# The first layer's output projection tile by tile, with tile 0's norm, turn and split inside tile 1's pass, four upper parts in a slot of the weight ring, and the gate's silu before a split

## The chip, the cores and the metric

One Trainium2 chip, the kernel on one of its cores. The metric is the time of one execution on the device in microseconds (us), from the profiler of the hardware. TensorE multiplies matrices, VectorE and ScalarE work elementwise, GpSimd does small leftovers, SyncE issues most loads from device memory.

## The reference, cut to what matters

Two decoder layers on 256 tokens of width 1024. The part around the change is the end of layer 0's mixer, the residual add, and the norm in front of its feed-forward network:

```python
h = h + even_mixer(rmsnorm(h, ln_mix_e[i]), ...)
h = h + swiglu(rmsnorm(h, ln_ffn_e[i]), ffn_w_gate[i], ffn_w_up[i], ffn_w_down[i])

def even_mixer(...):
    ...
    o_gla = rmsnorm(o_gla, gla_out_norm).reshape(B, T, GLA_HEADS * GLA_DV) * jax.nn.silu(g_out)
    ...
    mixed = jnp.concatenate([o_gla, o_swa], axis=-1)
    return mixed.astype(xn.dtype) @ w_out
```

Layer 1 is a second mixer and a mixture of 8 experts, two for each token.

## The kernel before

**Tiles.** The 256 tokens are two tiles of 128 rows (`tt`, tile 0 and tile 1). A weight matrix is cut into slabs of 512 columns of 1024 rows (2 MB), which SyncE loads into the seven slots of `ring`; a slab's slot is `place(n)`. A slab is used in four quarters. The quarters of the whole program are numbered; `OUT0_Q` = 20 is the first of layer 0's output projection (two slabs, eight quarters), `FFN_Q` = 28 the first of the feed-forward network.

**Two parts for a factor.** Each factor of a product is split into an upper part (rounded to the matmul's type) and a lower part (the rest). A quarter's upper part is made by ScalarE (`upper_part`, L1387) in a small buffer, its lower part by VectorE (`lower_part`, L1792) in place in the ring. The activations are split likewise (`xhi`, `xlo`). A product is three matmuls: upper with lower, lower with upper, upper with upper. The four buffers `fhi` lie on top of `pr`, where the projected values of the mixer are, so they can be filled only when these have been used; ScalarE waits for that on `lin_out_done` and `gated_ready`.

**Order.** Each engine has its own program, written out by hand, and they meet at counting semaphores; an instruction that waits holds up all behind it on its engine. Each quarter that TensorE has used counts up `parts_used`, and that frees the buffer of its upper part for the fourth quarter behind it, and with the last quarter of a slab the ring slot for SyncE.

**Around the change**, in order of time: the input projection in slabs (`project0`, L739 to L741), with the attention's small matmuls between its quarters; on ScalarE the gate's silus (L1453, two of 128x512, one for each tile), the softplus and the exponentials. GpSimd multiplies the gate by a gain (L2363), released by the silus. Then the linear attention's values (L1008, L1011), their squares on ScalarE (L1478), the normalisation and the gate on VectorE (L1951), the turn of the mix to columns (`turn_mix`, eight transposes for each tile, L759), its split (L1417, L1810), and the output projection `out_projection0` (L814 to L816): each quarter for both tiles in turn, 96 matmuls. VectorE adds the result to `h` (L1831); ScalarE sums its squares (L1318), GpSimd takes the power (L2341), VectorE scales the rows (L1671), TensorE turns them (`turn_input`, L719), VectorE multiplies by the norm's gain (L1679), ScalarE and VectorE split (L1395, L1799), and the feed-forward starts (L901 to L903), gate slab 0, up slab 0, gate slab 1 and so on. It needs both tiles for every matmul, the first half of the 1024 rows first. `keep_busy` (L711) issues matmuls whose result nobody reads.

SyncE's loads go in the order of the slabs (L489). The first two of the feed-forward go to slots 0 and 1, where the attention's probabilities lie, and wait for the turned mix:

```python
if n in (L0_FFN, L0_FFN + 1):
    sp.wait_ge(mixT_done, 4)
```

Of the kernel before, what the change touches and what calls it, by code (L numbers as in the profile page):

```python
# [14 lines left out]
P = 128  # L15
T = 256
TT = T // P
D = 1024
# [141 lines left out]
def build(nc, x, pos, consts, expert_consts, rowv, colv, w):  # L160
    with ExitStack() as ctx:
# [12 lines left out]
        def line(name, over=0):  # L174

            gap = (over - here()) % 512
            if gap:
# [233 lines left out]
        first_tile_done = sem("first_tile_done")  # L411
        out1_done = sem("out1_done")
# [72 lines left out]
        def _(sp):  # L485
# [202 lines left out]
        def upper(n):  # L688

            slot, kind, j, _ = QUARTERS[n]  # L690
            if kind == "in":
                c = in_width(slot, j)
                return pstage[n % 4][:, 0:2 * c].rearrange("p (k c) -> p k c", k=2)
            if OUT1_Q <= n < OUT1_Q + 4:
                return pstage[n - OUT1_Q][:, :].rearrange("p (k c) -> p k c", k=2)
# [5 lines left out]
        def _(pe):  # L701
# [61 lines left out]
            def out_projection1():  # L763

                for tt in range(TT):
                    for n in range(OUT1_Q, OUT1_Q + 8):
                        _, _, s, i = QUARTERS[n]
                        if s == 0 and i % 2 == 0:
                            pe.wait_ge(xlo_ready, 16 + 2 * tt + 1 + i // 2)
# [11 lines left out]
                        elif i == 3:  # L781
                            last.then_inc(out1_done, 1)
# [4 lines left out]
                        if (tt, s, i) == (1, 1, 2):  # L787
# [11 lines left out]

            def out_projection0():  # L800
                turn_mix(0, 1)
                keep_busy(ps[2], 6)
                n0 = OUT0_Q
                for n in range(n0, n0 + 8):
                    slot, _, s, i = QUARTERS[n]
                    if s == 0 and i % 2 == 0:
                        pe.wait_ge(xlo_ready, 4 + 3 + i // 2)
                    pe.wait_ge(lower_ready, n + 1)
                    w_hi, w_lo = upper(n), quarter(n, True)
                    for tt in range(TT):  # L810
                        bank = ps[2 * s + tt][:, :]
                        for k in range(2):
                            a, b = (v[:, 2 * i + k, tt * P:(tt + 1) * P] for v in (xhi, xlo))
                            mm(bank, a, w_hi[:, k, :], start=(i == k == 0), stop=False)  # L814
                            mm(bank, a, w_lo[:, k, :], start=False, stop=False)
                            last = mm(bank, b, w_hi[:, k, :], start=False, stop=(2 * i + k == KC - 1))  # L816
                        if (s, i, tt) == (1, 3, 0):
                            last.then_inc(first_tile_done, 1)
                    last.then_inc(parts_used, 1)
# [324 lines left out]
            out_projection1()  # L1144
# [148 lines left out]
        def _(act):  # L1293
# [19 lines left out]
            def sums_of_squares(k, rows_=None):  # L1313
                for tt in range(TT):
# [61 lines left out]
            def upper_part(n):  # L1376
# [6 lines left out]
                if n >= OUT1_Q + 4:  # L1383
# [65 lines left out]
            upper_parts(IN0_Q + 17, 1)  # L1449

            act.wait_ge(proj_out, 6)
            for tt in range(TT):
                A(pr[:, tt, GOUT:GOUT + 512], pr[:, tt, GOUT:GOUT + 512], ACT.Silu).then_inc(silu_ready, 1)  # L1453
            act.wait_ge(z_ready, 1)
# [19 lines left out]
            copy_probs(1)  # L1474
# [1026 lines left out]
```

## Time and profile before

| what | us |
|---|---|
| median of three runs | 1481.88 (1479.61 to 1482.49) |
| the profiled execution | 1481.21 |
| its span, from the first to the last instruction | 1479.0 |
| TensorE busy | 1428.7 (97% of the span) |
| VectorE busy | 1187.3 (80%) |
| ScalarE busy | 1018.6 (69%) |

The share of TensorE's busy time is an average: the last 969 us of the span are the experts, and the change lies in the first 150. TensorE's matmuls are pipelined, so the durations of neighbours overlap; the distance of their starts is their price. The granted clock of TensorE is 1.00 at 2.4 GHz and 0.50 at 1.2 GHz.

### The profile page before, as it was taken

What the parts mean: (1) busy time and instruction counts of PE and PEld (TensorE: products, weight loads), DVE (VectorE), ACT (ScalarE), POOL (GpSimd) and SP (SyncE); (2) the same over time, 40 slices, a digit from 0 to 9 for tenths busy, and PEclk for the clock granted to TensorE, in tenths of its full rate; (3) what the DMA queues carried; (4) which work ended last, traced back from release to release, by engine and by line L of the source; (5) the groups of instructions that cost most, each with busy time, mean ns of one, the idle gap of its engine ahead of it and who ended that gap; (6) DMA issues with size and microseconds to landing.
All of it is one profiled execution on the core that took longest, in us unless ns stands there. A gap on an engine that the chain in (4) does not pass through costs nothing.

```text
span 1479.0 us, 20370 instructions
## 1 busy us (share of the span) xinstructions
PE 1428.7 (97%) x7378; PEld 1198.4 (81%) x7379; DVE 1187.3 (80%) x1381; ACT 1018.6 (69%) x1273; POOL 51.0 (3%) x39
## 2 busy tenths in 40 slices
PE   7888999999999899999999999999999999999997
PEld 6676999988877688878888888888888888888885
DVE  5636555556767599989999999999999999999996
ACT  5634444435435387877887888888788888788885
POOL 0200000000111000000000000000000000000000
PEclk9999999999999999999999999999999999999999
DMA  9019453456202999999999999999999999999971
GB/s 364 33 58 374 154 205 121 143 175 212 100 8 92 414 360 382 360 341 375 382 352 409 376 340 411 386 349 389 387 374 362 400 380 344 401 386 339 410 292 16
DMA packets 186718, 434.75 MB, mean 294 GB/s; under 512 B 5520, under 2 KB 13856, under 8 KB 186656
## 3 DMA queue, kind: packets, MB, share of 16 engines
q1 hardware_dynamic: 182736, 425.61, 76.7%
q0 software_dynamic: 2160, 7.87, 2.2%
q8 instruction: 39, 0.64, 0.2%
q10 hardware_dynamic: 1760, 0.45, 0.1%
q14 instruction: 23, 0.19, 0.0%
HBM read 427.62 MB, written 6.29 MB: 293 GB/s over the span
## 4 chain that ended last, share of the span: by engine, by line
PE 90%; DVE 5%; ACT 3%; issue 1%; POOL 1%; DMA 0%; POOLq 0%; SPq 0%; ACTq 0%; DVEq 0%
PE ps L1205 21%; PE ps L1207 21%; PE ps L1206 21%; PE ps L901 3%; PE ps L903 3%; PE ps L902 3%; PE ps L739 2%; PE ps L741 2%; PE ps L740 2%; PE ps L1223 2%; PE ps L886 1%; PE ps L887 1%; PE ps L885 1%; PE ps L1043 1%; POOL sm L2341 1%
## 5 line engine op out<-in xcount | busy, mean ns | idle before, releaser
L2243 DVE TENSOR_TENSOR wlo<-ring,whi 128x1024 fp32r<-128x1024 f32 x672 | 811.9, 1224 | 61.9 <-ACT whi L1568 13.0
L1568 ACT ACTIVATE whi<-ring 128x1024 fp32r<-128x1024 f32 x672 | 711.5, 1062 | 171.8 <-PE ps L1207 171.6
L1205 PE MATMUL ps<-whi,xehi 128*128 128x512 f32 x896 | 354.9, 396 | 2.9 <-DVE wlo L2243 1.5
L1207 PE MATMUL ps<-wlo,xehi 128*128 128x512 f32 x896 | 350.0, 391 | 0.0
L1206 PE MATMUL ps<-whi,xelo 128*128 128x512 f32 x896 | 349.7, 390 | 0.0
L1205 PEld LDWEIGHTS ps<-whi,xehi 128*128 128x128 f32 x896 | 168.6, 188 | 37.5 <-DVE wlo L2243 1.6
L1207 PEld LDWEIGHTS ps<-wlo,xehi 128*128 128x128 f32 x896 | 168.6, 188 | 36.4
L1206 PEld LDWEIGHTS ps<-whi,xelo 128*128 128x128 f32 x896 | 168.8, 188 | 33.5
L1792 DVE TENSOR_TENSOR flo<-ring,fhi 128x1024 fp32r<-128x1024 f32 x78 | 95.2, 1225 | 92.1 <-ACT fhi L1387 92.1
L1205 PE MATMUL ps<-whi,ehhi 128*128 128x512 f32 x384 | 151.6, 395 | 0.0
L1207 PE MATMUL ps<-wlo,ehhi 128*128 128x512 f32 x384 | 149.6, 390 | 0.0
L1206 PE MATMUL ps<-whi,ehlo 128*128 128x512 f32 x384 | 149.5, 389 | 0.0
L1387 ACT ACTIVATE fhi<-ring 128x1024 fp32r<-128x1024 f32 x78 | 81.9, 1057 | 75.1 <-PE ps L903 35.7
L901 PE MATMUL ps<-xhi,fhi 128*128 128x256 f32 x352 | 99.8, 284 | 2.4 <-DVE xlo L1799 2.4
L903 PE MATMUL ps<-xhi,flo 128*128 128x256 f32 x352 | 99.6, 283 | 0.0
L902 PE MATMUL ps<-xlo,fhi 128*128 128x256 f32 x352 | 99.6, 283 | 0.0
L1207 PEld LDWEIGHTS ps<-wlo,ehhi 128*128 128x128 f32 x384 | 72.1, 188 | 15.3
L1206 PEld LDWEIGHTS ps<-whi,ehlo 128*128 128x128 f32 x384 | 72.2, 188 | 14.4
L1205 PEld LDWEIGHTS ps<-whi,ehhi 128*128 128x128 f32 x384 | 72.1, 188 | 14.3
L739 PE MATMUL ps<-pstage,xhi 128*128 128x512 f32 (+2 forms) x176 | 69.0, 392 | 12.0 <-DVE flo L1792 7.8
L1792 DVE TENSOR_TENSOR flo<-ring,pstage 128x1024 fp32r<-128x1024 f32 (+2 forms) x48 | 54.0, 1160 | 30.1 <-ACT pstage L1387 29.2
L901 PEld LDWEIGHTS ps<-xhi,fhi 128*128 128x128 f32 x352 | 67.5, 192 | 3.0 <-DVE xlo L1799 2.8
(336 smaller groups left out, 1648.0 us busy)
## 6 DMA issues: line engine op xcount, KB each, us to landing
ring<-exp_w_gate_dram SPq DMA_DIRECT2D x56, 2048.0 KB, 9.5
ring<-exp_w_up_dram SPq DMA_DIRECT2D x56, 2048.0 KB, 9.4
ring<-exp_w_down_dram SPq DMA_DIRECT2D x56, 2048.0 KB, 9.3
ring<-ffn_w_gate_dram SPq DMA_DIRECT2D x5, 2048.0 KB, 8.7
ring<-ffn_w_up_dram SPq DMA_DIRECT2D x5, 2048.0 KB, 12.1
ring<-ffn_w_down_dram SPq DMA_DIRECT2D x5, 2048.0 KB, 7.7
ring<-w_in_o_dram SPq DMA_DIRECT2D x5, 2048.0 KB, 7.5
ring<-w_in_e_dram SPq DMA_DIRECT2D x3, 2048.0 KB, 19.2
```

What stands on the lines that cost most here:

```text
L739: mm(bank, a, w_hi[:, k, :], start=(q == k == 0), stop=False)
L740: mm(bank, a, w_lo[:, k, :], start=False, stop=False)
L901: mm(bank, whi_[:, k, :], xhi[:, k, :], start=(k == 0), stop=False)
L902: mm(bank, whi_[:, k, :], xlo[:, k, :], start=False, stop=False)
L903: last = mm(bank, wlo_[:, k, :], xhi[:, k, :], start=False, stop=(k == KC - 1))
L1205: mm(bank, hi, whi[:, q, cols], start=start, stop=False)
L1206: mm(bank, lo, whi[:, q, cols], start=False, stop=False)
L1207: return mm(bank, hi, wlo[:, q, cols], start=False, stop=stop)
L1387: A(upper(n), quarter(n, False), ACT.Copy).then_inc(upper_ready, 1)
L1568: A(whi[:, q, :], ring[:, place(n), q * 1024:(q + 1) * 1024], ACT.Copy).then_inc(whi_ready, 1)
L1792: V.tensor_tensor(quarter(n, True), quarter(n, False), upper(n), ALU.subtract).then_inc(lower_ready, 1)
L2243: V.tensor_tensor(wlo[:, q, :], ring[:, place(MOE + r), q * 1024:(q + 1) * 1024], whi[:, q, :].bitcast(F32), ALU.subtract).then_inc(wlo_re ...
```

## The change

The output projection of layer 0 takes the function that layer 1's had, now with a parameter: all eight quarters for tile 0, then all eight for tile 1. Tile 1's mix is turned behind tile 0's second quarter, the normed tile 0 is turned behind tile 1's fourth. VectorE adds, norms and splits each tile by itself, and GpSimd takes a power for each. The upper parts of the first slab's four quarters get buffers of their own, `hold0`, in the ring slot of the feed-forward's third slab, whose load then waits until they are used; so they can be made before the attention's values are out. On ScalarE the silus move ahead of the split of quarter 17. The numbers of dummy matmuls change: 6 and 19 before, 9 and 7 now.

```diff
+        hold0 = [nc.alloc_sbuf_tensor_at(f"hold0_{i}", [P, 1024], F32R, offset=ring_at + 16384 * place(L0_FFN + 2) + 4096 * i)
+                 for i in range(4)]
...
                 if n in (L0_FFN, L0_FFN + 1):
                     sp.wait_ge(mixT_done, 4)
+                elif n == L0_FFN + 2:
+                    sp.wait_ge(parts_used, OUT0_Q + 4)
...
-            def out_projection1():
-
+            def out_projection(layer):
+
+                n0, x0, done = ((OUT0_Q, 4, out0_done), (OUT1_Q, 16, out1_done))[layer]
                 for tt in range(TT):
-                    for n in range(OUT1_Q, OUT1_Q + 8):
+                    for n in range(n0, n0 + 8):
...
                         if (tt, s, i) == (0, 0, 1):
-                            turn_mix(1, 1)
-                        if (tt, s, i) == (1, 1, 0):
+                            turn_mix(layer, 1)
+                        if layer == 0 and (tt, s, i) == (1, 0, 3):
+                            turn_input(xn, {0: (xn_ready, 1)})
+                        if layer == 1 and (tt, s, i) == (1, 1, 0):
                             turn_input(h, {0: (h_ready, 6)})
...
-            out_projection0()
-            keep_busy(ps[7], 19)
-            turn_input(xn, {0: (xn_ready, 1), 1: (xn_ready, 2)})
-            pe.wait_ge(xlo_ready, 10)
+            out_projection(0)
+            keep_busy(ps[7], 9)
+            turn_input(xn, {1: (xn_ready, 2)})
+            keep_busy(ps[3], 7)
+            pe.wait_ge(xlo_ready, 11)
             feed_forward()
...
             copy_turned(0, [(4, 0), (5, 512), (6, 1024)])
+            act.wait_ge(proj_out, 6)
+            for tt in range(TT):
+                A(pr[:, tt, GOUT:GOUT + 512], pr[:, tt, GOUT:GOUT + 512], ACT.Silu).then_inc(silu_ready, 1)
             upper_parts(IN0_Q + 17, 1)
 
-            act.wait_ge(proj_out, 6)
-            for tt in range(TT):
-                A(pr[:, tt, GOUT:GOUT + 512], pr[:, tt, GOUT:GOUT + 512], ACT.Silu).then_inc(silu_ready, 1)
...
             copy_probs(1)
+            upper_parts(OUT0_Q, 4)
             for tt in range(TT):
                 act.wait_ge(lin_out_done, tt + 1)
...
-            upper_parts(OUT0_Q, 2)
             upper_mix(0, 0)
-            act.wait_ge(gated_ready, 2)
-            upper_parts(OUT0_Q + 2, 2)
+            upper_parts(OUT0_Q + 4, 2)
             upper_mix(0, 1)
-            for n in range(OUT0_Q + 4, FFN_Q + 2):
-                upper_part(n)
-            act.wait_ge(h_ready, 4)
-            sums_of_squares(1)
-            for n in range(FFN_Q + 2, FFN_Q + 4):
-                upper_part(n)
-            upper_x(xT_ready, 4)
+            upper_parts(OUT0_Q + 6, 2)
+            sums_of_squares(1, (2, 4), (0,))
+            upper_x(xT_ready, 4, (0,))
+            upper_parts(FFN_Q, 2)
+            sums_of_squares(1, (2, 4), (1,))
+            upper_parts(FFN_Q + 2, 2)
+            upper_x(xT_ready, 4, (1,))
...
             divide(1)
+            lower_parts(OUT0_Q, 3)
             dve.wait_ge(lin_sq_ready, 2)
...
-            output_projection(0, OUT0_Q, 4, 2)
-            dve.wait_ge(h_ready, 4)
-            input_rms(1)
-            scale_rows(1)
-            split_turned_input(1, 8, x32, xlo)
+            lower_mix(0, 4, 0)
+            lower_parts(OUT0_Q + 3, 2)
+            lower_mix(0, 4, 1)
+            lower_parts(OUT0_Q + 5, 3)
...
+            add_output0(0, 0)
+            add_output0(0, 1)
+            turned_input1(0)
+            add_output0(1, 0)
+            lower_parts(FFN_Q, 2)
+            add_output0(1, 1)
+            turned_input1(1)
...
-            rsqrts(rstd[:, 2:4])
+            rsqrts(rstd[:, 2:3])
+            rsqrts(rstd[:, 3:4])
```

`add_output0(tt, s)` adds one bank to half a tile of `h` once that bank's pass is done; `turned_input1(tt)` takes the mean, scales, multiplies the turned banks by the gain and makes the lower halves, for one tile.

Three places where the instructions stand otherwise. First ScalarE in the middle of the input projection, before (`pstage` are the buffers of the input projection's upper parts; L1349 copies turned heads, L1453 is the silu, L1455 the exponential of the softplus):

```order
L1387 ACTIVATE pstage_53<-ring 128x1024 [waits parts_used,slot_full4]
L1349 ACTIVATE ring<-ps 128x512 [waits head_T_done] x3
L1387 ACTIVATE pstage_54<-ring 128x1024 [waits parts_used,slot_full4]
L1453 ACT_TABLE_LOAD
L1453 ACTIVATE pr<-pr 128x512 [waits proj_out]
L1453 ACTIVATE pr<-pr 128x512
L1455 ACT_TABLE_LOAD
L1455 ACTIVATE ws<-ws 128x512 [waits z_ready]
```

and now (with the line numbers of the changed kernel, where the split is L1379 and the silu L1443):

```order
L1379 ACTIVATE pstage_53<-ring 128x1024 [waits parts_used,slot_full4]
L1339 ACTIVATE ring<-ps 128x512 [waits head_T_done] x3
L1443 ACT_TABLE_LOAD
L1443 ACTIVATE pr<-pr 128x512 [waits proj_out]
L1443 ACTIVATE pr<-pr 128x512
L1379 ACTIVATE pstage_54<-ring 128x1024 [waits parts_used,slot_full4]
L1447 ACT_TABLE_LOAD
L1447 ACTIVATE ws<-ws 128x512 [waits z_ready]
```

The table load and the two silus moved ahead of one split, which waits for TensorE. Second, VectorE between the attention's last division and the output projection, before (L1692 is the mean, L1951 the gate, L1776 the softmax values):

```order
L1768 RECIPROCAL sm<-sm 128x8 [waits dve_steps]
L1692 TENSOR_SCALAR sm<-sm 128x8 [waits lin_sq_ready,dve_steps]
L1951 SCALAR_TENSOR_TENSOR xn<-ps,sm,pr 128x128 [waits gain_done,rsqrt_ready]
L1776 TENSOR_TENSOR xn<-ps,sm 128x512 [waits pv_done]
L1792 TENSOR_TENSOR flo_62<-ring,fhi_49 128x1024 [waits upper_ready]
L1810 TENSOR_TENSOR xlo<-ps,xhi 128x4x128 [waits xhi_ready] x2
L1792 TENSOR_TENSOR flo_62<-ring,fhi_50 128x1024 [waits upper_ready]
L1810 TENSOR_TENSOR xlo<-ps,xhi 128x4x128 [waits xhi_ready] x2
L1792 TENSOR_TENSOR flo_62<-ring,fhi_51 128x1024 [waits upper_ready]
```

and now (the lower part is L1783, the mean L1683, the lower mix L1801):

```order
L1759 RECIPROCAL sm<-sm 128x8 [waits dve_steps]
L1783 TENSOR_TENSOR flo_66<-ring,hold_0_57 128x1024 [waits upper_ready,dve_steps]
L1783 TENSOR_TENSOR flo_66<-ring,hold_1_58 128x1024 [waits upper_ready]
L1783 TENSOR_TENSOR flo_66<-ring,hold_2_59 128x1024 [waits upper_ready]
L1683 TENSOR_SCALAR sm<-sm 128x8 [waits lin_sq_ready]
L1923 SCALAR_TENSOR_TENSOR xn<-ps,sm,pr 128x128 [waits gain_done,rsqrt_ready]
L1767 TENSOR_TENSOR xn<-ps,sm 128x512 [waits pv_done]
L1801 TENSOR_TENSOR xlo<-ps,xhi 128x4x128 [waits xhi_ready] x2
L1783 TENSOR_TENSOR flo_66<-ring,hold_3_60 128x1024 [waits upper_ready]
L1783 TENSOR_TENSOR flo_67<-ring,fhi_49 128x1024 [waits upper_ready]
L1801 TENSOR_TENSOR xlo<-ps,xhi 128x4x128 [waits xhi_ready] x2
L1783 TENSOR_TENSOR flo_67<-ring,fhi_50 128x1024 [waits upper_ready]
```

Three lower parts stand ahead of the normalisation, and tile 0's lower mix follows the values at once. Third, TensorE at the end of the output projection, before (L711 are the dummies, L719 the turns):

```order
L816 MATMUL ps<-fhi_52,xlo 128x512
L711 MATMUL ps<-mbf,idb 128x512 x19
L719 MATMUL ps<-con,xn 128x128 [waits xn_ready]
L719 MATMUL ps<-con,xn 128x128 x7
L719 MATMUL ps<-con,xn 128x128 [waits xn_ready]
L719 MATMUL ps<-con,xn 128x128 x7
L901 MATMUL ps<-xhi,fhi_49 128x256 [waits lower_ready,xlo_ready]
```

and now:

```order
L786 MATMUL ps<-fhi_52,xlo 128x512
L718 MATMUL ps<-mbf,idb 128x512 x9
L726 MATMUL ps<-con,xn 128x128 [waits xn_ready]
L726 MATMUL ps<-con,xn 128x128 x7
L718 MATMUL ps<-mbf,idb 128x512 x7
L890 MATMUL ps<-xhi,fhi_49 128x256 [waits lower_ready,xlo_ready]
```

One of the two turns is gone from behind the pass; it stands four quarters earlier.

## Rows read from the trace of the kernel before

**Rows 1.** The page, the chain that ended last: share of the span by engine.
```profile
PE 90%; DVE 5%; ACT 3%; issue 1%; POOL 1%; DMA 0%; POOLq 0%; SPq 0%; ACTq 0%; DVEq 0%
```

**Rows 2.** Stretches: length; busy PE, PEld, DVE, ACT, POOL (instructions); clock; DMA share, GB/s.
```profile
68.00:74.00 6.00, 6.00 (x19) 4.73 (x20) 3.37 (x6) 1.70 (x5) 1.25 (x1) 0.55 0.00 0
98.00:105.00 7.00, 7.00 (x60) 6.61 (x60) 1.06 (x3) 1.14 (x8) 0.00 (x0) 0.56 0.00 0
115.30:137.20 21.90, 21.90 (x97) 17.95 (x98) 12.02 (x12) 6.36 (x6) 0.00 (x0) 1.00 1.05 410
...
146.00:148.00 2.00, 1.69 (x12) 1.49 (x12) 1.90 (x4) 1.22 (x2) 0.00 (x0) 1.00 1.05 410
...
510.00:1479.00 969.00, 956.57 (x4352) 788.11 (x4350) 891.45 (x899) 779.40 (x853) 22.35 (x15) 1.00 0.96 358
```

**Rows 3.** TensorE's timeline: start, length, instruction, count, in brackets idling before it.
```profile
67.94 0.79 PE L739 MATMUL ps<-pstage,xhi 128*128 128x512 f32 x1 [3.85 <-ACT pr L1327]
...
97.90 1.12 PE L852 MATMUL ps<-con,ring 128*128 128x128 f32 x4 [2.61 <-DVE ring L1758]
...
115.27 0.50 PE L814 MATMUL ps<-fhi,xhi 128*128 128x512 f32 x1 [1.61 <-DVE xlo L1810]
...
142.16 1.97 PE L719 MATMUL ps<-con,xn 128*128 128x128 f32 x16 [0.72 <-DVE xn L1671]
146.18 0.39 PE L901 MATMUL ps<-xhi,fhi 128*128 128x256 f32 x1 [2.06 <-DVE xlo L1799]
...
148.18 0.39 PE L901 MATMUL ps<-xhi,fhi 128*128 128x256 f32 x1 [0.30 <-DVE xlo L1799]
```

**Rows 4.** ScalarE's timeline, 49 to 58 us.
```profile
49.81 1.56 ACT L1349 ACTIVATE ring<-ps 128x512 f32<-128x512 f32 x3
53.12 1.06 ACT L1387 ACTIVATE pstage<-ring 128x1024 fp32r<-128x1024 f32 x1 [1.76 <-PE ps L741]
54.19 1.28 ACT L1453 ACT_TABLE_LOAD   x1
55.49 1.15 ACT L1453 ACTIVATE pr<-pr 128x512 f32<-128x512 f32 x2
...
57.95 0.63 ACT L1455 ACTIVATE ws<-ws 128x512 f32<-128x512 f32 x1
```

**Rows 5.** VectorE's timeline: the input of the exponential, and one instruction at two places.
```profile
54.84 0.69 DVE L1899 SCALAR_TENSOR_TENSOR ws<-ws 128x512 f32<-128x512 f32 x1
...
57.90 1.20 DVE L1748 SCALAR_TENSOR_TENSOR sm<-sm,row 128x8 f32<-128x8 f32 x1
...
87.07 0.17 DVE L1748 SCALAR_TENSOR_TENSOR sm<-sm,row 128x8 f32<-128x8 f32 x1
```

**Rows 6.** GpSimd's timeline: the products of the gate with its gain.
```profile
56.20 2.88 POOL L2363 TENSOR_TENSOR pr<-pr,row 128x512 f32<-128x512 f32 x2 [13.43 <-ACT pr L1453]
```

**Rows 7.** VectorE's timeline, 106 to 148 us.
```profile
106.47 0.17 DVE L1692 TENSOR_SCALAR sm<-sm 128x8 f32<-128x8 f32 x1 [6.29 <-ACT ws L1478]
...
111.07 1.22 DVE L1792 TENSOR_TENSOR flo<-ring,fhi 128x1024 fp32r<-128x1024 f32 x1
112.20 1.28 DVE L1810 TENSOR_TENSOR xlo<-ps,xhi 128x512 fp32r<-128x512 f32 x2
...
142.85 1.89 DVE L1679 TENSOR_TENSOR qkT<-ps,col 128x512 f32<-128x512 f32 x3
...
146.65 1.47 DVE L1799 TENSOR_TENSOR xlo<-qkT,xhi 128x512 fp32r<-128x512 f32 x2
```

**Rows 8.** ScalarE's timeline, 102 to 146 us.
```profile
102.66 0.28 ACT L1478 ACTIVATE ws<-ps 128x128 f32<-128x128 f32 x1 [6.74 <-PE ps L1011]
...
110.27 1.09 ACT L1417 ACTIVATE xhi<-ps 128x512 fp32r<-128x512 f32 x2 [2.01 <-PE ps L759]
...
138.08 1.06 ACT L1318 ACTIVATE xn<-h 128x1024 f32<-128x1024 f32 x1 [5.04 <-DVE h L1831]
...
143.58 1.83 ACT L1395 ACTIVATE xhi<-qkT 128x512 fp32r<-128x512 f32 x3 [1.42 <-DVE qkT L1679]
```

More of the change, by code:

```diff
@@ L411, in build @@
         first_tile_done = sem("first_tile_done")
+        out0_done = sem("out0_done")
         out1_done = sem("out1_done")
@@ L693, in upper @@
                 return pstage[n % 4][:, 0:2 * c].rearrange("p (k c) -> p k c", k=2)
+            if OUT0_Q <= n < OUT0_Q + 4:
+                return hold0[n - OUT0_Q][:, :].rearrange("p (k c) -> p k c", k=2)
             if OUT1_Q <= n < OUT1_Q + 4:
@@ L781, in out_projection1 @@
                         elif i == 3:
-                            last.then_inc(out1_done, 1)
+                            last.then_inc(done, 1)
                         if (tt, s, i) == (0, 0, 1):
-                            turn_mix(1, 1)
-                        if (tt, s, i) == (1, 1, 0):
+                            turn_mix(layer, 1)
+                        if layer == 0 and (tt, s, i) == (1, 0, 3):
+                            turn_input(xn, {0: (xn_ready, 1)})
+                        if layer == 1 and (tt, s, i) == (1, 1, 0):
                             turn_input(h, {0: (h_ready, 6)})
-                        if (tt, s, i) == (1, 1, 2):
+                        if layer == 1 and (tt, s, i) == (1, 1, 2):
                             route(0)
@@ L798, in route @@
                     last.then_inc(router_done, 1)
[L800 to L809, printed above, removed]
-                    for tt in range(TT):
[L811 to L819, printed above, removed]
             def scores(n):
@@ L1311, in _, with sums_of_squares @@
             act.dma_start(rw[:, :, :], rows(w["router_w"][0])).then_inc(late_in, 16)
-            def sums_of_squares(k, rows_=None):
-                for tt in range(TT):
+            def sums_of_squares(k, rows_=None, tiles=range(TT)):
+                for tt in tiles:
                     c = TT * k + tt
@@ L1382, in upper_part @@
                     act.wait_ge(slot_full[place(slot)], 16 * fills(slot))
-                if n >= OUT1_Q + 4:
+                if OUT0_Q + 4 <= n < OUT0_Q + 8:
+                    act.wait_ge(gated_ready, 2)
+                elif n >= OUT1_Q + 4:
                     act.wait_ge(gated_ready, 4)
@@ L1811, in lower_mix @@
                                     ALU.subtract).then_inc(xlo_ready, 1)
-            def output_projection(layer, n0, x0, follow):
-                lower_part(n0)
-                lower_mix(layer, x0, 0)
-                lower_part(n0 + 1)
-                lower_mix(layer, x0, 1)
-                for n in range(n0 + 2, n0 + 8):
-                    lower_part(n)
-                for u in range(4):
-                    s, tt = u // 2, u % 2
-                    if u == 2:
-                        for n in range(n0 + 8, n0 + 8 + follow):
-                            lower_part(n)
-                    if u == 2:
-                        dve.wait_ge(first_tile_done, 2 * layer + 1)
-                    else:
-                        dve.wait_ge(parts_used, n0 + 4 * s + 4)
-                    hs = h[:, tt, s * 512:(s + 1) * 512]
-                    V.tensor_tensor(hs, hs, ps[u][:, :], ALU.add).then_inc(h_ready, 1)
             def feed_forward():
@@ L1954, in _, with add_output0, turned_input1 @@
             take_values(1)
-            output_projection(0, OUT0_Q, 4, 2)
-            dve.wait_ge(h_ready, 4)
-            input_rms(1)
-            scale_rows(1)
-            split_turned_input(1, 8, x32, xlo)
+            lower_mix(0, 4, 0)
+            lower_parts(OUT0_Q + 3, 2)
+            lower_mix(0, 4, 1)
+            lower_parts(OUT0_Q + 5, 3)
+            def add_output0(tt, s):
+                if tt == 0:
+                    dve.wait_ge(out0_done, s + 1)
+                else:
+                    dve.wait_ge(parts_used, OUT0_Q + 4 * s + 4)
+                hs = h[:, tt, s * 512:(s + 1) * 512]
+                V.tensor_tensor(hs, hs, ps[2 * s + tt][:, :], ALU.add).then_inc(h_ready, 1)
+            def turned_input1(tt):
+                dve.wait_ge(sumsq_ready, TT + tt + 1)
+                rsqrt_mean(rstd[:, TT + tt:TT + tt + 1], ssq[:, TT + tt:TT + tt + 1], D)
+                V.tensor_scalar(xn[:, tt, :], h[:, tt, :], rstd[:, TT + tt:TT + tt + 1], None, ALU.mult).then_inc(xn_ready, 1)
+                copy_turned_input(1, x32, ((tt, 0), (tt, 1)))
+                lower_x(8, ((tt, 0), (tt, 1)))
+            add_output0(0, 0)
[5 more added lines that the diff above has]
+            turned_input1(1)
             for n in range(FFN_Q + 2, FFN_Q + 4):
```

10 lines of the change are left out of this document (5 added, 5 removed).

## The prediction, as it was made

> **What bounds the kernel now.** The chain of work that ended last is TensorE's for 90% of the span [rows 1], so first ask where TensorE is not working. The table of stretches [rows 2] says: hardly anywhere after 510 us (956.57 of 969 us busy), and not in the output projection either, busy for all 21.90 us. What can be won lies in front of and behind that pass, and in the two stretches with a granted clock of 0.55 and 0.56, half speed for most of their length.
>
> TensorE's timeline [rows 3] gives the waits with what ended them. At 67.94 it takes up the last slab of the input projection after 3.85 us of idling, released by a ScalarE copy. At 115.27 it starts the output projection, released by VectorE's lower halves of the mix (L1810). The pass ends at 115.27 + 21.90 = 137.17; then come 19 dummy matmuls, the turn of the normed input at 142.16, and the feed-forward at 146.18 and, for its second half, 148.18. Each of these steps feeds the next. TensorE hardly waits later, and what it waits for then hangs on its own progress, so what is won by 148.18 should reach the end.
>
> **The silus.** ScalarE's timeline [rows 4]: its turned copies end at 49.81 + 1.56 = 51.37, it idles 1.76 us for the slot of quarter 17, splits it at 53.12, loads a table (1.28), does both silus (1.15), loads another and starts the exponential at 57.95. From there the chain of waits stays on ScalarE to the copy that releases TensorE at 67.94. With the silus ahead of the split, table load and silus fill the idle stretch and run 51.37 to 53.82; the split, whose slot was free at 53.12, runs to 54.88, the table load to 56.16. The exponential could start 57.95 - 56.17 = 1.78 us earlier, if its input is there. That input is VectorE's L1899, at 54.84 for 0.69, done at 55.53 [rows 5].
>
> But the silus release GpSimd's gain multiplications, two in 2.88 us from 56.20 [rows 6]. In that stretch VectorE's L1748 took 1.20 us at 57.90; the same instruction took 0.17 at 87.07 [rows 5]. It ended at 59.10, GpSimd at 59.08: it waited GpSimd out. GpSimd's two products would now start at 53.36 (2.84 us earlier, like the silus) and end by 56.24. L1899, which reads SBUF twice as L1748 does, then sits in their middle and ends when they have ended plus most of its own time: I put that at 56.0 + 0.6 = 56.6, since the first product of the 2.88, too, may have waited for a VectorE instruction. The gain is 57.95 - 56.6 = 1.35. Bounds: 1.78 if VectorE isn't held up, 1.1 if the products take all their 2.88 again; I take 1.35, since L1748 is the nearest row. The maxima behind L1899 lose nothing: before, it was they that waited GpSimd out.
>
> The Trainium skill says why it speaks against moving the silus ("SBUF — State Buffer", section "Who interferes with whom"): a VectorE instruction with two SBUF inputs and a GpSimd instruction that reads SBUF exclude each other for a whole instruction. By that rule the term is 1.35, without it 1.78; L1748's 1.20 us agrees with it.
>
> The clock is the second half of this term. After the 3.85 us of idling, 68 to 74 us ran at 0.55 [rows 2, 3]; at full clock its work would take 6.00 x 0.55 = 3.3 us, so half speed costs 2.7. The idle time becomes 3.85 - 1.35 = 2.5, as TensorE's own work in front hardly moves. Nearest rows: 2.06 us of idling before 146.18 left 146 to 148 at 1.00; 2.61 us before 97.90 was followed by 0.56 in 98 to 105 [rows 2, 3]. Bounds of this part: 0 to 2.7. 2.5 is nearest to 2.61: I take 0.
>
> **The output projection starts earlier.** Before, VectorE did: split of quarter 20 at 111.07, tile 0's lower mix at 112.20 (two in 1.28), split of quarter 21, tile 1's lower mix, and only tile 1's first released TensorE at 115.27 [rows 3, 7]. Now the first three lower parts are made before the normalisation, and the four upper ones too. Cover: ScalarE idles 6.74 us before 102.66, and four splits at 1.06 (as at 53.12) fit [rows 4, 8]; VectorE idles 6.29 us before 106.47, and three splits at 1.22 fit [rows 7]. Without cover they would cost 4.2 and 3.7 us. Tile 0's upper mix is there in time (ScalarE 110.27, two in 1.09), so the lower mix runs at 111.07 and TensorE starts at 111.07 + 0.7 = 111.78: 3.49 earlier. The six dummy matmuls that went away lay in idle time.
>
> **The pass.** Its 96 matmuls remain, 21.90 us, 1.37 for each of the now 16 quarters [rows 2]. Two turns of eight transposes move into it, together as long as the sixteen at 142.16, 1.97 [rows 3]: tile 1's mix behind quarter 1, the normed tile 0 in the middle of tile 1's pass. So it takes 23.87 and ends at 135.65, 1.52 earlier. The first turn's time was in front of the pass before, the second's behind it.
>
> Does the pass starve? In tile 0's pass, quarters 5 to 7 start at 111.78 + 0.98 + 5 x 1.37 = 119.6, 121.0 and 122.3. VectorE first makes tile 1's lower mix: the turn ends at 111.78 + 2 x 1.37 + 0.98 = 115.5, an upper half takes 0.55, the two lower halves 1.28, so 117.3; then the three lower parts at 1.22 are there at 118.5, 119.7 and 120.9 [rows 7, 8], 1.1 to 1.4 us early. The turn in tile 1's pass is reached at 123.7 + 4 x 1.37 = 129.2; tile 0's sums are complete at 123.7, and the chain from there to a normed tile, 3.93 by the next paragraph, ends at 127.6, 1.6 us early. I cost both at nothing; each microsecond beyond these covers would be paid in full.
>
> **Behind the pass** only tile 1 is left. Before, the end of the pass to the turn took 142.16 - 137.17 = 4.99, with two squares; one square less (1.06 at 138.08) makes 3.93: turn at 139.58. The small steps in between, VectorE's mean and GpSimd's power, are done once per tile now; the 3.93 keeps the price they had for both. From the turn: 0.69 to the first multiplied bank (142.85), 0.73 to its upper half (143.58), which takes 0.61 (three in 1.83), 0.73 for the lower half (two in 1.47) [rows 3, 7, 8]; 2.8 in all, feed-forward at 142.4. Its first half took at most 148.18 - 146.18 - 0.30 = 1.7, and the second lower half comes 0.7 behind the first, so the second half starts at 144.1 where it started at 148.18: 4.1 earlier. That is 3.49 from the start, less 1.97 for the turns, and 2.6 from the tail. The 16 dummies that are left lie in waits.
>
> SyncE's two first loads of the feed-forward now wait for the turn of tile 1's mix inside the pass, 115.5, and before for the same turn ahead of it. The first is due when tile 1's fifth quarter frees a buffer for ScalarE's split, 131.5: 16 us for a 2 MB slab that takes 5.1 us at 410 GB/s [rows 2].
>
> **Sum.** 1.35 + 0 + 4.1 = 5.5 us. The profiled execution took 1481.21 us (span 1479.0 and 2.2 around it): 1475.7. It lay 0.7 below the median of the three runs, 1481.88, which I count in the range. About 0.2%, 3 us, is what a measurement of this kernel can tell from no change.
>
> **Rivals.** (A) The forecast, 1475.7, likeliest between 1474.6 and 1477.0: 0.55.
>
> (B) The clock stays up after the shortened idle stretch: 2.7 more, 1473.0. For it: idling of 2.06 did no harm. Against it: 2.61 did. 0.22. The Trainium skill ("TensorE: Matmul & The Clock Gate", Part 1) says that the same kernel can show different numbers of slow matmuls from run to run; with one traced execution, no row here shows that.
>
> (C) The pass starves: VectorE's in-order queue puts tile 1's lower mix ahead of the lower parts of quarters 5 to 7, and the turn of tile 0 stands in TensorE's queue ahead of four quarters. If these come 2 to 4 us beyond their covers, 1477.7 to 1479.7. For it: the covers are only 1.1 to 1.6. Against it: they rest on rows of the same instructions. 0.12.
>
> (D) The clock falls at the new gap before the last turn: nine dummies at 0.23 end at 137.7, the turn comes at 139.6. If it falls, up to 2.7 is lost, 1478.4. 1.9 us of idling is below the 2.06 that did no harm. 0.07.
>
> (E) Slower: the ring slot that holds the four upper parts. SyncE's in-order queue now stops at the feed-forward's third slab until tile 1's fourth quarter is done, 129.2, with four more loads behind it. At 5.1 us that slab lands near 136. ScalarE wants its first tile when TensorE has done five quarters of the feed-forward, 142.4 + 5 x 3 = 157, two halves of 1.5 to 1.7 to a quarter. Every microsecond of landing after 157 costs one; slower than before from about 163 on. The lead of 20 us speaks against it. 0.04.
>
> **Range and chances.** A and B are faster by more than 3 us (0.77), most of C and D too: faster 0.85, same 0.11, slower 0.04. The range takes in B below and C and D above: 1472.0 to 1478.8.
>
> **What would show it.** The exponential 1.35 earlier and L1899 stretched to about 1.7 us; TensorE idling 2.5 us instead of 3.85 before the last slab, and half speed after it or not (B); the output projection starting 0.7 us after VectorE's values of the second tile are out, where it started 4.2 us after them (111.07 to 115.27); both tiles' passes without a gap (C); 8.4 us from the end of the pass to the feed-forward's second half instead of 11.0 (D); no wait on a slab (E). The forecast is wrong if the splits that moved ahead of the normalisation delay it, or if a new wait opens in the pass.

## The result, and the profile after

The first comparison gave 1470.59 us, the median of seven executions (1470.43 to 1475.88), against 1480.11 for the kernel before: ratio 0.9939, 95% interval 0.993 to 0.9949. The forecast, 1475.7, had the direction right and the size too small; the result lies 1.4 below the low end of its range. Two later comparisons of the same two kernels, told below, gave medians of 1475.33 and 1471.76 for the changed one, and that spread turned out to be the matter.

The page after, its span, the busy time of each engine, and the chain that ended last (as [rows 1]):

```profile
span 1468.5 us, 20349 instructions
...
PE 1423.3 (97%) x7365; PEld 1195.7 (81%) x7370; DVE 1187.0 (81%) x1382; ACT 1017.9 (69%) x1273; POOL 51.1 (3%) x40
...
PE 91%; DVE 4%; ACT 2%; issue 1%; POOL 1%; DMA 0%; POOLq 0%; SPq 0%; ACTq 0%; DVEq 0%
```

The profiled execution took 1470.73 us; its span is 10.5 shorter than before. TensorE's share of the chain is 91% where it was 90%. TensorE's timeline after, the rows that answer to [rows 3] (start, length, instruction, in brackets the idling before it):

```profile
66.24 0.79 PE L746 MATMUL ps<-pstage,xhi 128*128 128x512 f32 x1 [2.55 <-ACT pr L1317]
...
95.21 0.66 PE L841 MATMUL ps<-con,ring 128*128 128x128 f32 x4 [2.61 <-DVE ring L1749]
...
103.82 1.09 PE L766 MATMUL ps<-con,xn 128*128 128x128 f32 x8 [0.60 <-DVE xn L1923]
106.05 0.50 PE L784 MATMUL ps<-hold,xhi 128*128 128x512 f32 x1 [1.13 <-DVE xlo L1801]
...
129.96 1.89 PE L718 MATMUL ps<-mbf,idb 128*128 128x512 bf16 x8
133.46 0.77 PE L726 MATMUL ps<-con,xn 128*128 128x128 f32 x5 [1.61 <-DVE xn L1945]
...
136.29 0.39 PE L890 MATMUL ps<-xhi,fhi 128*128 128x256 f32 x1 [0.22 <-DVE xlo L1790]
...
137.82 0.28 PE L890 MATMUL ps<-xhi,fhi 128*128 128x256 f32 x1
```

The last row is the feed-forward's second half, which no longer waits. Of the nine dummies behind the pass the first has no row here: the pass's last matmul starts at 129.50 and the weight load of the first dummy at 129.73, so the pass ends at 129.73 and not at 129.96. The stretches after, as [rows 2] (length; busy PE, PEld, DVE, ACT, POOL; clock; DMA share, GB/s):

```profile
66.24:69.64 3.40, 3.40 (x8) 2.72 (x9) 2.08 (x4) 1.67 (x4) 0.00 (x0) 0.50 0.00 0
68.00:74.00 6.00, 6.00 (x28) 4.94 (x28) 2.86 (x6) 2.17 (x5) 1.39 (x1) 0.86 0.00 0
95.20:102.00 6.80, 6.79 (x83) 6.45 (x84) 4.73 (x7) 4.09 (x18) 1.03 (x1) 1.00 0.01 2
...
106.05:129.96 23.91, 23.84 (x112) 19.72 (x114) 15.17 (x20) 8.85 (x12) 0.55 (x1) 1.00 0.69 253
136.30:138.30 2.00, 2.00 (x17) 2.00 (x17) 2.00 (x3) 1.11 (x1) 0.00 (x0) 1.00 1.01 418
```

Both half-speed stretches of the first layer have changed. The one behind the last slab's start lasted 3.4 us, where 68 to 74 had stood at 0.55 [rows 2]; the one behind the attention's second turn is gone, though TensorE had idled the same 2.61 us ahead of it [rows 3].

Going from mark to mark on TensorE's timeline gives the span's 10.5 us: 0.23 lay ahead of everything (the slab that started at 45.77 now starts at 45.54). The way to the last slab is 1.47 shorter, from there to the attention's second turn 0.99, from that to the turn of the mix 3.07 (109.58 less 97.90 against 103.82 less 95.21), from there to the feed-forward's first half 4.13, and the second half's start gains 0.47 more. Another 0.13 lies between it and the second layer; from the slab there that starts at 384.80 before and at 374.31 now, both kernels take 1094.2 us to the end. The parts that the forecast worked out are thus 1.47 where it had 1.35, and 4.60 where it had 4.1. The 4.06 between them are the clock, which it had put at 0.

### The profile page after: what moved, and what is told of

Read it like the earlier page. It is cut to its first block, busy times and chain, and to the rows that moved or that the text cites. A ratio compares the mean times of both kernels' runs of the same rounds, so it can differ in the third digit from the quotient of the medians.

```text
span 1468.5 us, 20349 instructions
## 1 busy us (share of the span) xinstructions
PE 1423.3 (97%) x7365; PEld 1195.7 (81%) x7370; DVE 1187.0 (81%) x1382; ACT 1017.9 (69%) x1273; POOL 51.1 (3%) x40
## 3 DMA queue, kind: packets, MB, share of 16 engines
HBM read 427.62 MB, written 6.29 MB: 295 GB/s over the span
## 4 chain that ended last, share of the span: by engine, by line
PE 91%; DVE 4%; ACT 2%; issue 1%; POOL 1%; DMA 0%; POOLq 0%; SPq 0%; ACTq 0%; DVEq 0%
PE ps L1195 21%; PE ps L1197 21%; PE ps L1196 21%; PE ps L890 3%; PE ps L891 3%; PE ps L892 3%; PE ps L746 2%; PE ps L1213 2%; PE ps L747 2%; PE ps L748 2%; PE ps L874 1%; PE ps L876 1%; PE ps L875 1%; PE ps L784 1%; PE ps L786 1%; PE ps L785 1%
## 5 line engine op out<-in xcount | busy, mean ns | idle before, releaser
L1783 DVE TENSOR_TENSOR flo<-ring,fhi 128x1024 fp32r<-128x1024 f32 x74 | 90.1, 1224 | 85.3 <-ACT fhi L1379 85.3
L1379 ACT ACTIVATE fhi<-ring 128x1024 fp32r<-128x1024 f32 x74 | 77.7, 1057 | 63.0 <-PE ps L892 35.7
L1783 DVE TENSOR_TENSOR flo<-ring,pstage 128x1024 fp32r<-128x1024 f32 (+2 forms) x48 | 54.0, 1159 | 29.9 <-ACT pstage L1379 28.9
L1379 ACT ACTIVATE pstage<-ring 128x1024 fp32r<-128x1024 f32 (+2 forms) x48 | 46.0, 989 | 32.8 <-PE ps L748 27.4
```

What stands on the lines that cost most here:

```text
L1379: A(upper(n), quarter(n, False), ACT.Copy).then_inc(upper_ready, 1)
L1783: V.tensor_tensor(quarter(n, True), quarter(n, False), upper(n), ALU.subtract).then_inc(lower_ready, 1)
```

## The experiments

One table stands for all the traces. Each number is the distance between two starts on TensorE's timeline, in us: A from the slab at 45.5 to the last slab, B to the attention's second turn, C to the first turn of the mix, D to the output projection, E to the feed-forward, F to a slab of the second layer's input projection, the one at 384.80 in the kernel before (the expectations call these two slabs the first ones). "Half" is the time at a granted clock of 0.50 from A to F.

| kernel | A | B | C | D | E | F | half |
|---|---|---|---|---|---|---|---|
| before | 22.17 | 29.96 | 11.68 | 5.69 | 30.91 | 238.62 | 13.7 |
| before_again | 22.20 | 29.96 | 10.02 | 5.69 | 30.94 | 239.51 | 13.7 |
| silu_only | 20.72 | 30.27 | 10.17 | 5.69 | 30.94 | 239.53 | 13.7 |
| outproj_only | 22.17 | 29.56 | 11.38 | 2.23 | 30.24 | 238.04 | 13.7 |
| before_busy2 | 22.20 | 30.02 | 8.69 | 5.69 | 30.96 | 238.58 | 6.8 |
| before_busy12 | 22.20 | 27.40 | 8.69 | 5.69 | 30.92 | 239.60 | 3.4 |
| after | 20.70 | 28.97 | 8.61 | 2.23 | 30.24 | 238.02 | 3.4 |
| after_again | 20.73 | 28.97 | 11.41 | 2.23 | 30.24 | 238.03 | 10.2 |
| after_third | 20.72 | 28.87 | 8.62 | 2.23 | 30.27 | 238.03 | 6.8 |
| after_busy12 | 20.73 | 27.40 | 8.62 | 2.22 | 31.81 | 238.03 | 3.4 |
| after_busy123_gain | 20.33 | 27.46 | 8.62 | 2.23 | 30.28 | 238.06 | 0 |
| after_late_splits | 20.71 | 30.26 | 10.20 | 5.64 | 32.32 | 238.05 | 17.1 |
| late_splits_busy | 20.72 | 29.01 | 8.68 | 5.63 | 30.26 | 238.04 | 6.8 |

**Each part alone.** First the kernel before with the silus moved, and the changed kernel with them put back:

```diff
             copy_turned(0, [(4, 0), (5, 512), (6, 1024)])
-            upper_parts(IN0_Q + 17, 1)
             act.wait_ge(proj_out, 6)
...
+            upper_parts(IN0_Q + 17, 1)
```

> The kernel before with only the silus ahead of the split. Theory 1, the excess over the forecast (some 4 us) came from TensorE's clock in front of the output projection, because the silus shifted that stretch in time: TensorE takes up the last slab 1.5 earlier, the half-speed stretch behind it is about half as long (1.0 more), and the clock does not fall in the idle 2.6 us of the attention's second turn (3.0 more): 5 to 6 us faster than before. Theory 2, the excess belongs to the tile-by-tile output projection: 1.4 to 1.5 faster.

> The changed kernel with the silus back behind the split, so that all up to the attention's values stands as in the kernel before. Theory 1: the clock falls at both places as before, and 4.1 to 4.3 us are gained. Theory 2: 7 to 8 us.

Measured: 1478.83 us against 1480.58, ratio 0.9985 (0.9976 to 0.9994), and 1476.63, ratio 0.9975 (0.9966 to 0.9984). In the table each part changes its own columns, and no others but by half speed: the silus A by 1.47, the output projection D by 3.46, E by 0.7 and F by 0.6. The medians give 1.8 and 4.0, 5.7 together, about the forecast. So neither part alone brings the missing microseconds, and neither theory, which each put them on one part, holds; both kernels still show 13.7 us of half speed.

**The clock held up in the kernel before.** Dummy matmuls keep TensorE at work in the gap of the attention's second turn (`before_busy2`), and in the last slab's gap as well:

```diff
+                        if g == 5:
+                            keep_busy(ps[0], 8)
                         if g >= 2:
...
+            keep_busy(ps[1], 11)
             pe.wait_ge(proj_out, 8)
```

> The kernel before with 8 dummy matmuls in the idle 2.6 us of the attention's second turn and nothing else. Theory 1: the clock stays at 1.00 from 98 to 105, 3.0 us faster than before. Theory 2, half speed there costs nothing on the path: 0.

> The same and 11 dummy matmuls in the idle 3.85 us ahead of the last slab of the input projection. Theory 1: both half-speed stretches go, 5.7 us faster than before (3.0 and 2.7). Theory 2: 0.

Measured: 1478.88, ratio 0.999 (0.9981 to 0.9999), and 1477.37, ratio 0.9979 (0.997 to 0.9988). In both traces the stretches aimed at are gone, as theory 1 had it, but the medians gained 1.7 and 3.2 where it had 3.0 and 5.7. The stretches of `before_busy12`, two of them those of [rows 2]:

```profile
68.00:74.00 6.00, 6.00 (x31) 5.04 (x31) 4.12 (x9) 2.27 (x5) 1.38 (x1) 1.00 0.00 0
98.00:105.00 7.00, 6.32 (x65) 5.77 (x61) 2.45 (x10) 4.39 (x19) 1.64 (x1) 1.00 0.01 2
141.40:144.80 3.40, 3.40 (x17) 3.30 (x16) 3.22 (x4) 1.61 (x2) 0.00 (x0) 0.50 0.89 346
```

So matmuls that compute nothing took 3.2 us off the median, more than half of the forecast for the whole change. B fell from 29.96 to 27.40 and C from 11.68 to 8.69: the two half-speed stretches of before were worth 2.6 and 3.0. Of these 5.6, part came back: the clock fell at a new place, behind the start of the feed-forward, where F is 1.0 longer. In the same trace the way from there to the end is 1.6 longer as well (1095.8 against 1094.2).

**The same kernels traced again.** Both without any edit:

> The kernel before, unchanged, for a second trace of it. Theory 1 (the kernel decides where TensorE's granted clock falls): half-speed stretches again at about 67 and 97 us, each some 7 us long, and the span again 1479.0 us within 0.3. Theory 2 (where the clock falls differs from execution to execution of one kernel): the first layer's stretches lie elsewhere, or one of the two is missing, and the span differs by about 1.7 us for each 3.4 us of half speed more or less.

> The changed kernel, unchanged, for a second trace and more executions of it. Theory 1: one half-speed stretch of 3.4 us from about 66 us, none at 95 us, the steps at the same places within 0.3 us, and most executions at 1470.4 to 1470.6 us at a mean granted clock of 0.992 to 0.993. Theory 2: the stretch at 95 us comes back in this trace or another one stands somewhere in the first 150 us, and the median lies between 1472 and 1476 us at a mean clock of 0.989 to 0.991; the output projection still starts 3.5 us sooner after the attention's turns than in the kernel before.

Measured: 1480.47 against 1480.58 for itself, ratio 0.9998 (0.9989 to 1.0007); and for the changed kernel 1475.33 (1472.41 to 1475.82), ratio 0.9958 (0.9945 to 0.9971). The profiled execution of `after_again` took 1475.79. Its timeline and two of its stretches:

```profile
67.03 0.50 PE L746 MATMUL ps<-pstage,xhi 128*128 128x512 f32 x1 [2.55 <-ACT pr L1317]
...
96.00 1.11 PE L841 MATMUL ps<-con,ring 128*128 128x128 f32 x4 [2.60 <-DVE ring L1749]
...
109.64 0.50 PE L784 MATMUL ps<-hold,xhi 128*128 128x512 f32 x1 [1.14 <-DVE xlo L1801]
```

```profile
96.00:103.00 7.00, 7.00 (x60) 6.52 (x60) 4.56 (x6) 2.95 (x10) 0.00 (x0) 0.58 0.00 0
109.64:133.55 23.91, 23.84 (x113) 19.71 (x115) 15.17 (x20) 8.85 (x12) 0.55 (x1) 1.00 0.69 254
```

This is the changed kernel with the stretch at the second turn back: the idling ahead of it is the same (2.60, 2.61 in the first trace), the granted clock 0.58 here and 1.00 there, and C is 2.80 longer. A, D, E and F agree within 0.03. The second trace of before shows the same thing from the other side: 98 to 105 stood at 0.78 and not at 0.56, and a new half-speed stretch lies behind the start of the feed-forward:

```profile
98.00:105.00 7.00, 6.82 (x71) 6.32 (x72) 1.18 (x4) 2.29 (x17) 0.00 (x0) 0.78 0.01 2
145.40:148.90 3.50, 3.50 (x19) 3.50 (x18) 3.40 (x4) 1.92 (x2) 0.00 (x0) 0.51 0.97 378
```

Theory 1 of these two, that the kernel decides where the clock falls, is refuted. The Trainium skill ("TensorE: Matmul & The Clock Gate", Part 1) says that one kernel can show different numbers of slow matmuls from run to run; these traces agree, with 2.80 us in C between two of them.

**The gaps filled in the changed kernel**, with 8 and 7 dummies at the places of `before_busy12`:

> The changed kernel with TensorE kept busy by matmuls that nothing reads in the two gaps of the first layer ahead of the last slab (2.55 us) and of the attention's second turn (2.61 us). Theory 1: the stretch at half speed from 66 us goes, none takes its place, and the time falls by 1.7 us to about 1468.8 us. Theory 2: it goes from 66 us, but half-speed stretches come elsewhere (as at 141 us when the same was done to the kernel before), and the time is that of the changed kernel within 1 us.

Measured: 1470.85 (1470.58 to 1473.9), ratio 0.994 (0.9927 to 0.9953). Theory 2 had the place right: B is 27.40, but in this trace the clock fell at 105.79, and the output projection paid for it.

```profile
105.80:109.20 3.40, 3.40 (x9) 2.62 (x9) 2.59 (x3) 1.22 (x2) 0.00 (x0) 0.50 0.00 0
```

E is 31.81 where it was 30.24. The 1.57 us of the first stretch (B 28.97 in the first trace) had moved from B to E. The time is within 1 us of the changed kernel's first median alone; against its 1475.33 of the same session it is 4.5 lower, but the intervals of the two ratios overlap, so a gain is not shown.

**One step undone: late splits.** The early splits are put back, the rest stays:

```diff
             copy_probs(1)
-            upper_parts(OUT0_Q, 4)
...
+            upper_parts(OUT0_Q, 4)
             upper_mix(0, 0)
...
             divide(1)
-            lower_parts(OUT0_Q, 3)
...
+            lower_parts(OUT0_Q, 3)
             lower_mix(0, 4, 0)
```

> The changed kernel with one part undone: four upper parts and three lower parts of the output projection's weights are made where they were made before, behind the squares and behind the values, and no longer ahead of them. Theory 1 (the forecast's step: the earlier start alone is worth 3.49 us): the output projection starts 3.5 us later than in the changed kernel, counted from the attention's turn of the mix, and the time is 1470.5 + 3.5 = 1474.0 us. Theory 2 (the longer idle ahead of the output projection lets the clock fall as well): a half-speed stretch begins there, and the time is 1476 to 1478 us. Theory 3 (VectorE and ScalarE wait there anyway, so that the order of the splits does not matter): 1470.5 to 1471.5 us.

Measured: 1479.72 (1477.44 to 1483.46), ratio 0.9997 (0.9987 to 1.0007). That is 9.1 above the first median of the changed kernel and 4.4 above that of the same session, and none of its gain over the kernel before is left; both theories had less. D is 5.64: the step itself is 3.4, as theory 1 had it. Against the first trace of the changed kernel B is longer by 1.3, C by 1.6 and E by 2.1, each with more half speed. E's is the one that the idling ahead of the output projection may have brought; B and C lie ahead of the step and cannot be its doing. TensorE's row, and the stretch around it:

```profile
111.97 0.79 PE L784 MATMUL ps<-hold,xhi 128*128 128x512 f32 x1 [4.54 <-DVE xlo L1801]
```

```profile
109.60:116.40 6.80, 4.43 (x11) 3.47 (x12) 5.18 (x6) 0.40 (x1) 0.00 (x0) 0.50 0.00 0
```

It is no exact way back, as the kernel before had six dummies in that gap and idled 1.61 [rows 3]. So the same kernel was run with 14 dummies there, and the changed kernel a third time beside it:

```diff
             turn_mix(0, 0)
+            keep_busy(ps[2], 14)
             out_projection(0)
```

> The kernel with late splits, with 14 matmuls that nothing reads behind the first turn of the mix, so that TensorE idles there 1.2 us instead of 4.5. It tells the step's own price from the clock's. Theory 1 (3.5 us are the step's, and the rest of that kernel's loss was half-speed time): no fall of the clock ahead of the output projection, its start still 5.6 us behind the start of the turn of the mix, and from the first slab's start to the second layer's 327.4 + 3.5 = 330.9 us plus 0.415 us for each us at half speed. Theory 2 (the late splits cost more by themselves): 333 us or more by the same reckoning.

> The changed kernel once more, in another session. Theory 1 (the change takes 5.5 us of work and waiting off the path at an equal clock; the rest of what was measured is half-speed time of the first layer that differs between executions): from the first slab's start near 45.5 us to the second layer's first slab it needs 327.4 us plus 0.415 us for each us at half speed in between, whatever that is in this trace, and its times lie in 1470.4 to 1476. Theory 2 (the change keeps the clock up by itself): 3.4 us of half speed in the first layer or none, and the median at 1470.5 us.

Measured: 1474.54 (1473.74 to 1476.14), ratio 0.9957 (0.9944 to 0.997); and 1471.76 (1470.59 to 1475.46), ratio 0.9943 (0.9929 to 0.9956). TensorE in `late_splits_busy` (x13: one record of 14 is missing):

```profile
104.24 1.97 PE L766 MATMUL ps<-con,xn 128*128 128x128 f32 x8 [0.67 <-DVE xn L1923]
106.43 3.60 PE L718 MATMUL ps<-mbf,idb 128*128 128x512 bf16 x13 [0.22 <-issue]
109.87 0.50 PE L784 MATMUL ps<-hold,xhi 128*128 128x512 f32 x1
```

The output projection starts no sooner (D 5.63), but at full clock: E is back at 30.26, 2.06 shorter. The median is 5.2 lower than without the dummies, but in another session, and B and C, which lie ahead of the dummies, are 2.8 of it. The clock did fall ahead of it, at 104.28, which theory 1 had excluded, but it was up again under the dummies at 107.7. Against the changed kernel of the same session it is 2.8 slower; by D the step's price is 3.4. The reckoning with 0.415 us for each us at half speed missed, however: it gave 333.7 us from A to F and 332.3 was measured, and for `after_third` 330.2 against 328.7. The second stretch of `after_third` shows why:

```profile
90.10:93.60 3.50, 3.01 (x13) 2.29 (x12) 3.02 (x10) 1.28 (x6) 0.00 (x0) 0.51 0.79 307
95.00:102.00 7.00, 6.65 (x82) 6.31 (x82) 5.03 (x8) 5.25 (x20) 0.88 (x1) 1.00 0.01 2
```

The work ahead of the second turn ran into the wait that followed it: TensorE idled 1.70 there where it had idled 2.61, and B is not longer than in the first trace (28.87, 28.97). What half speed cost here depended on the work and the waiting under it.

**All three gaps filled, and the gain held back**, the attempt at a better version; GpSimd's products wait until VectorE's operand of the exponential is written:

```diff
             turn_mix(0, 0)
+            keep_busy(ps[2], 4)
...
                 pool.wait_ge(silu_ready, tt + 1)
+                pool.wait_ge(z_ready, 1)
```

> The changed kernel with TensorE kept busy in the three gaps of the first layer ahead of the last slab, of the attention's second turn and of the output projection, and GpSimd's two gain products held back until the chain that the last slab waits for is through. Theory 1: VectorE's L1870 takes 0.7 us instead of 1.6, the last slab starts 0.9 us sooner, no half-speed stretch lies between 45 and 110 us, and from the first slab's start to the second layer's it takes 327.4 - 0.9 = 326.5 us; the time is 1468.5 to 1470.5 us. Theory 2 (half-speed time comes elsewhere instead, as behind the pass at 141 us in the kernel before with its gaps filled): 328 us or more, and 1470.5 to 1474 us.

Measured: 1471.47 (1470.76 to 1472.06), ratio 0.9931 (0.9918 to 0.9944). No half speed lies between A and F, the only such trace, and A to F is 327.0 against 328.8 in the first trace of the changed kernel. Its half-speed stretch in the second layer was longer, though (447.4 to 454.2). The median is 0.3 under that of the changed kernel in the same session, and the intervals overlap: not shown to be faster, but its five executions lie within 1.3 us, the six of the changed kernel within 4.9. Theory 1 was thus near in the distance, theory 2 right in the time. Its VectorE rows, the first now the input of the exponential:

```profile
56.08 0.69 DVE L1874 SCALAR_TENSOR_TENSOR ws<-ws 128x512 f32<-128x512 f32 x1
...
59.14 1.20 DVE L1743 SCALAR_TENSOR_TENSOR sm<-sm,row 128x8 f32<-128x8 f32 x1
```

## Why the prediction fell short, point by point

**The silus** were forecast at 1.35, between 1.1 and 1.78; A says 1.47 (about 20.7 against 22.2) in every kernel that has them, and more only in the last experiment. ScalarE, VectorE and GpSimd after (as [rows 4 to 6]):

```profile
49.59 1.55 ACT L1339 ACTIVATE ring<-ps 128x512 f32<-128x512 f32 x3
51.16 1.28 ACT L1443 ACT_TABLE_LOAD   x1
52.45 1.15 ACT L1443 ACTIVATE pr<-pr 128x512 f32<-128x512 f32 x2
53.51 1.04 ACT L1379 ACTIVATE pstage<-ring 128x1024 fp32r<-128x1024 f32 x1
54.57 1.28 ACT L1447 ACT_TABLE_LOAD   x1
56.26 0.63 ACT L1447 ACTIVATE ws<-ws 128x512 f32<-128x512 f32 x1 [0.41 <-DVE ws L1870]
```

```profile
54.63 1.60 DVE L1870 SCALAR_TENSOR_TENSOR ws<-ws 128x512 f32<-128x512 f32 x1
...
58.59 0.17 DVE L1739 SCALAR_TENSOR_TENSOR sm<-sm,row 128x8 f32<-128x8 f32 x1
```

```profile
53.16 2.51 POOL L2359 TENSOR_TENSOR pr<-pr,row 128x512 f32<-128x512 f32 x2 [10.63 <-ACT pr L1443]
```

The exponential starts 1.69 sooner, of which 0.23 lay ahead of the first mark, and waits 0.41 for VectorE's L1870, which took 1.60 against 0.69 before (forecast: about 1.7). The instruction that took 1.20 [rows 5] is back at 0.17. With the products held back the roles are exchanged again, 0.69 and 1.20, and A falls by another 0.40 to 20.33: 1.85 in all, where the bound with VectorE not held up was 1.78. These runs agree with the rule of the Trainium skill that the prediction weighed ("SBUF — State Buffer", section "Who interferes with whom"): 1.60 and 1.20 beside GpSimd's products, 0.69 and 0.17 without.

**The output projection** was forecast at 4.1: 3.49 for the start, 1.97 to be paid in the pass, 2.6 from the tail. D gives 3.46. The cover for the moved splits just held, as VectorE's rows show (the three lower parts and the mean behind them):

```profile
97.06 3.50 DVE L1783 TENSOR_TENSOR flo<-ring,hold 128x1024 fp32r<-128x1024 f32 x3
100.72 0.17 DVE L1683 TENSOR_SCALAR sm<-sm 128x8 f32<-128x8 f32 x1 [0.16 <-ACT ws L1471]
```

The 6.29 us of idling that the forecast counted on [rows 7] were long because the matmuls ahead ran at half speed: behind the same three splits 2.50 was left over in `after_again`, at half speed there, and 0.16 here, at full clock. A fourth split of 1.2 would not have fitted. The pass took 23.68 (106.05 to 129.73, forecast 23.87), with no gap: rival C did not come. `outproj_only`, whose output projection started at 110.13, has the row of all nine dummies and the same 23.68:

```profile
133.81 2.12 PE L718 MATMUL ps<-mbf,idb 128*128 128x512 bf16 x9
```

So the two turns cost 1.78 and not 1.97. VectorE's normed tile 0 was there at 121.63, 1.8 us ahead of its turn at 123.40 (forecast 1.6). From the end of the pass to the second half it took 8.09 (129.73 to 137.82), where 8.4 was forecast and 11.0 stood before: the tail was worth 2.92. The turn came 3.73 behind the pass and not 3.93, since the mean and the power, kept at their price for two tiles, got cheaper for one (the power 0.55 where it was 0.69); the rest lay in the split behind it. Together 3.46 - 1.78 + 2.92 = 4.60. After 1.61 us of idling at 133.46 the clock stood at 1.00 (rival D did not come), and between 136 and 330 us no engine's wait ended with a load (rival E did not come; by the prediction's own numbers, 129.2 + 5.1, its slab would land at 134.3 and not near 136, on which nothing hung).

**The clock** is the step that failed: "2.5 is nearest to 2.61: I take 0". The term for half-speed time was 0, and the profiled execution measured 4.06: 0.99 for the stretch behind the last slab and 3.07 for the one behind the attention's second turn. The first was bounded rightly (0 to 2.7), but its value was taken from one row, as if the length of the idling decided. It did not: the clock after 2.61 us of idling was 0.56, 0.78, 1.00 and 0.58 in four traces of the two kernels, and after 2.53 to 2.55 us the stretch lasted 3.4 us in four traces of kernels with the silus moved and 6.8 in two, `after_late_splits` and `silu_only`. The second stretch stood in [rows 2] at 0.56 and had no term and no rival, because its gap was not touched. Rival B, the nearest, had half of its mechanism in the wrong place: the first stretch was halved, not gone, and the larger gain came at the second.

**What the change itself is worth.** At an equal clock it takes 6.2 us off: A 1.47, D 3.46, E 0.67, F 0.6 (of which 0.47 is the wait of the second half). In B and C it takes off nothing of its own: with the two gaps filled, B is 27.40 before and after, and C 8.69 and 8.62. The forecast's 5.5 was 0.7 short of that. Of the 5.1 us between 1475.7 and the first median, another 3.3 are the clock, and 1.1 the start: the forecast set out from one execution at 1481.21, and the median of seven was 1480.11. The second median, 1475.33, lies next to the forecast, but by luck: the change's own part was larger than forecast, and half-speed time took some of it back.

Of the changed kernel's 18 executions in three sessions, 8 lie at 1470.4 to 1470.8, 4 at 1472.4 to 1473.2 and 6 at 1475.3 to 1475.9, and the first and the third session each have all three groups; those of before lie between 1479.3 and 1483.2 in all sessions. The traced execution with as much half speed in the first layer as 10.2 us took 1475.79, the two with 3.4 and 6.8 (half of it under a wait) 1470.73 and 1470.68. Besides C's 2.80 the slow one lost 1.4 in the second layer, where 3.4 us of half speed fell onto that layer's output projection (460.3 to 463.7) and in the first trace ahead of it (448.5 to 451.9), and 0.8 before the first mark.

**What stays open.** Why the clock falls in one execution and not in the next, and whether the change makes falls rarer in itself. All three traces of it have a 3.4 us stretch in B where before has 6.8, which suggests it; `after_late_splits`, equal up to there, has 6.8 with the same idling, which speaks against it. What the traces do show is when the clock fell. Of the 16 half-speed stretches that the thirteen traces have at these two gaps, the nine of 6.8 us began at least 0.57 us before TensorE took up work again, and the seven of 3.4 us at most 0.53 before it, or after it: in `after_late_splits` 0.62 before, in the changed kernel 0.01 before, 0.72 after and 0.24 before. The medians of the three sessions differ by 9.5, 5.3 and 9.0 us: 6.2, and 3.3 more, 0.9 less and 2.8 more. In the executions traced, differences of this kind are half-speed time, in its amount or in what lay under it; that the remainder is of the change's making is not shown.

## What to carry to other kernels

Before a stretch at half speed is counted as fixed, price it from the trace as a term of its own, also where the change does not touch the gap ahead of it, and let the range reach to all of them gone: here two of them were worth 5.6 us, as much as the whole forecast. Trace a kernel twice before a difference of a few microseconds is explained, and compare distances between marks, which agreed within 0.03 us from trace to trace where the clock was equal. A cover measured beside half-speed work shrinks when that work speeds up.

## What the runs showed of the hardware

Fourteen matmuls that nobody reads, put into a gap of 4.54 us, made the pass behind them 2.06 us shorter (E 32.32 and 30.26), though it started no sooner (D 5.64 and 5.63). With the same 2.6 us of idling ahead of it, one instruction was followed by a granted clock of 1.00 in one trace of a kernel and of 0.58 in the next. And 3.4 us at half speed cost 1.57 us under a dense pass (E 31.81 against 30.24) and nothing measurable under a wait (B 28.87 with a second stretch, 28.97 without).
